# Moving row sums, split-product copies and head norms between engines, the order of the last expert loads, and one chunk across the recurrence, in a two-block float32 transformer kernel

## The chip, the cores and the metric

The kernel runs on one core of a Trainium2 chip, in one launch. The core has TensorE (PE, matmuls; its weight loads are listed as PEld), VectorE (DVE), ScalarE (ACT), GpSimd (POOL) and SyncE (SP), which here issues every transfer between HBM and the on-chip SBUF. Matmul results go to PSUM, eight banks of 512 float32 per partition. The metric is the device time of one execution in microseconds (us); lower is better.

## The reference

All tensors are float32, one sequence of 256 tokens with 1024 features. The first block (two layers of feed-forward, window attention, a gated linear recurrence and memory attention) is not touched by the change and is left out here. The second block is one hybrid layer, and then come the routed experts:

```python
x = rmsnorm(x, final_norm)                      # end of the first block
h = rms_norm(x, norm1_gain)
q, k, v, p_rwkv, p_gate = split(h @ w_in)
q, k = rms_norm(q, q_norm_gain), rms_norm(k, k_norm_gain)     # per head of 64
att = merge of three dilated window attentions over 12 heads, with a relative bias
o = wkv7_scan(...)                              # the recurrence over 8 heads of 64
o = ((o - mean(o)) * rsqrt(var(o) + GN_EPS)) * ln_w + ln_b    # per head
o = (o + bonus) * g
y_att, y_rwkv = att @ w_att_out, o @ w_rwkv_out
x = x + (gates[:D] * y_att + gates[D:] * y_rwkv) @ w_out

h = rms_norm(x, norm2_gain)
grp = softmax(h @ w_group_router + b_group_router)       # 4 groups, the best one
sel = softmax(expert logits of that group)               # 8 experts, the best 2
gates = grp_p * top_p / sum(top_p)
for each of 32 experts e, for its tokens:
    y += gate * ((silu(h @ w_gate[e]) * (h @ w_up[e])) @ w_down[e])
x = x + y
```

## The kernel before

One program is written out for each engine, slot by slot; the order of an engine's work is the order in which its program is written, and semaphores tie the engines together. There is no planner.

**Chunks.** The dense weights come as a stream of chunks of 128 x 2048 float32 (1 MB), one per slot. SP loads a chunk into one of three `raw` buffers; ScalarE's `high(q)` (L542) writes its rounded part, VectorE's `low(q)` (L690) what is left, into two rings of three. TensorE forms a product as three single-pass matmuls (type float32r) of 256 columns: high by high, high by low, low by high. A plain float32 matmul is shown as two records. `high(q + 2)` and `low(q + 2)` are issued in slot s, between the other work of that slot.

**Second block** (`second_tensor`, `second_scalar`, `second_vector`, `second_pool`; 32 slots, about 1364 to 1694 us). Slots 0 to 8 give queries, keys and values, token by token. In slot 7 the per-head norms are applied to queries and keys: VectorE makes 48 inverse roots behind `low(9)`, scales the first 128 tokens (L1607), GpSimd the other 128 (L1708); then TensorE turns queries and keys (L1249) in six groups. Slots 9 to 24 give the recurrence's inputs and the gates of the branches (bank s % 3, read by VectorE one slot later, L1568 to L1574). The attention runs in six units over the same slots: scores (L1042), softmax, GpSimd's division (L1713), turn (L1051), product with the values (L1069). In unit 5 GpSimd also multiplies the residual by the final gain and by its inverse root, 2048 elements each (L1717, L1719). In slots 15 to 17 VectorE and ScalarE mix each token with the one before (`mixed`, L1619).

The recurrence's inputs `v`, `a`, `b`, `k` are turned in slots 19, 20, 21, 22 (L1102). The recurrence `wkv()` stands ahead of slot `HELD` = 23; its matrices lie in the rings of chunks, so the chunks HELD and HELD + 1 are split only inside and behind it. It is followed by the per-head statistics of its output: a sum product (L1190), chunk 23, `head_sums` (L1083), chunk 24, `spread` (L1076), and a VectorE chain (L1663 to L1671) with one ScalarE copy (L1417) to `rwkv_split`. Chunks 25 (attention out), 26 and 27 (recurrence out) and 28 to 31 (output) follow (L1178).

**Routing** (`third_*`, about 1694 to 1728 us). TensorE turns the residual to rows (L1817), forms the logits (L1821) and the sums of the squares which ScalarE has made (L1827). VectorE makes the inverse root, the logits, and the choice of two experts (`first_top`). ScalarE scales the rows (L1945) and does the exponentials. TensorE then counts places (L1831 to L1835) and clears four output banks with a product of zeros (L1840).

**Experts** (about 1723 to 2190 us). 32 experts in 16 pairs; each has 64 places for tokens. Per pair p: gather of the tokens by a 0/1 matrix `sel` (L1849), `gate_up` for two halves of the hidden features (L1864), SiLU (L1953) and product (L2057), turn (L1870), `down` in two halves (L1902), moves of the outputs out of PSUM (L1961, L2076), and the scatter (L1882), which adds the outputs to banks 4 to 7 by the turned `gsel`, the selection times the gates (L2036, L1875). The scatter of pair p - 1 is issued in pair p. All of these are plain float32 matmuls. Each pair has four units; a unit is a gate-and-up block of 2 MB and a down block of 1 MB. Seven buffers hold the former, six the latter. SP waits for each buffer's last use and issues in the order written in `third_sync` (L1767, L1773): per turn of the loop four gate_up units, then four down units.

After the last pair VectorE adds the banks to the residual rows (L2080) and SP stores four parts (L1803). At the end GpSimd clears the block's 32 late semaphores, all engines meet, and `experts_phase` reads the highest count of tokens of an expert (`value_load`) and branches: its path for more than 64 tokens isn't taken here.

## Time and profile before

| | us |
|---|---|
| median of 3 runs | 2198.36 (2198.17 to 2201.86) |
| profiled execution | 2202.65 |
| its span | 2200.9 |

Busy time and share of the span in the profiled execution:

| engine | busy us | share | instructions |
|---|---|---|---|
| TensorE | 2089.3 | 95% | 16644 |
| weight loads | 1792.5 | 81% | 16644 |
| VectorE | 1117.3 | 51% | 1236 |
| ScalarE | 793.9 | 36% | 926 |
| GpSimd | 283.8 | 13% | 131 |

The profile shows one execution. Times of instructions are from the span's start. A matmul's end is modelled, so neighbouring matmuls overlap in the list; how fast they follow each other is read from the start of the first and of the last, or from the chain of waits. The chain is followed back from the last instruction: at each step to what released it. "issue" is time in which an engine waited for nothing that the profile shows. PEclk is the granted clock of TensorE, 1.00 for 2.4 GHz and 0.50 for 1.2 GHz.

### The profile page before, as it was taken

The numbers are of one execution on the slowest core, as the hardware profiler recorded it, in microseconds if no ns is written. First come the engines' busy times: TensorE is split into PE (matmuls) and PEld (weight loads), VectorE is DVE, ScalarE is ACT, GpSimd is POOL, SyncE is SP. The second block draws the span as 40 slices with busy tenths as digits, with TensorE's granted clock in tenths as the row PEclk, the third lists the DMA queues.
The fourth block names the chain that finished last, engine by engine and source line by source line (L and its number), as shares of the span: only waits on it lengthen the run. The fifth ranks groups of instructions, "written<-read, shape, count | busy, mean of one in ns | idle before, by whom it ended". The sixth has DMA issues, their size and how long they took to land.

```text
span 2200.9 us, 37286 instructions
## 1 busy us (share of the span) xinstructions
PE 2089.3 (95%) x16644; PEld 1792.5 (81%) x16644; DVE 1117.3 (51%) x1236; ACT 793.9 (36%) x926; POOL 283.8 (13%) x131
## 2 busy tenths in 40 slices
PE   6999999999999999999999999998969799999997
PEld 6999889999999999889999999897869344444442
DVE  6565556766556564656676546567664211111111
ACT  4443355644334344346644344546022100000000
POOL 4312111002112211211002112021000000000000
PEclk9999999999999999999999999999989899999999
DMA  6554533554555555433454554532028699999993
GB/s 232 179 190 166 174 132 115 175 190 173 181 183 192 184 190 192 154 134 116 172 190 166 181 190 156 215 106 100 19 78 344 256 427 426 425 425 424 425 426 153
DMA packets 61699, 470.69 MB, mean 214 GB/s; under 512 B 11233, under 2 KB 12385, under 8 KB 13281
## 3 DMA queue, kind: packets, MB, share of 16 engines
q1 hardware_dynamic: 61536, 468.27, 56.0%
q8 instruction: 133, 2.18, 0.4%
q14 instruction: 30, 0.24, 0.0%
HBM read 467.20 MB, written 1.05 MB: 213 GB/s over the span
## 4 chain that ended last, share of the span: by engine, by line
PE 84%; DVE 8%; ACT 4%; POOL 2%; issue 1%; DMA 0%; SPq 0%; DVEq 0%; ACTq 0%; POOLq 0%
PE psum L330 39%; PE psum L342 13%; PE psum L1864 10%; PE psum L1902 5%; PE psum L1849 3%; PE psum L1882 3%; DVE weights_low L690 2%; PE psum L1025 2%; PE psum L1178 2%; PE psum L1126 2%; ACT weights_high L542 1%; POOL probabilities L2280 1%; DVE inputs_a_low L694 1%; DVE inputs_b_low L694 1%; DVE mixed L1619 1%
## 5 line engine op out<-in xcount | busy, mean ns | idle before, releaser
L690 DVE TENSOR_TENSOR weights_low<-weights_raw,weights_high 128x2048 fp32r<-128x2048 f32 x246 | 575.1, 2341 | 328.0 <-ACT weights_high L542 327.4
L542 ACT ACTIVATE weights_high<-weights_raw 128x2048 fp32r<-128x2048 f32 x246 | 470.3, 1914 | 712.5 <-PE psum L330 461.8
L330 PE MATMUL psum<-inputs_a_high,weights_high 128*128 128x256 f32 x1744 | 502.0, 288 | 22.3 <-DVE weights_low L690 20.6
L330 PE MATMUL psum<-inputs_a_low,weights_high 128*128 128x256 f32 x1744 | 494.6, 284 | 0.0
L330 PE MATMUL psum<-inputs_a_high,weights_low 128*128 128x256 f32 x1744 | 494.4, 283 | 0.0
L330 PEld LDWEIGHTS psum<-inputs_a_high,weights_high 128*128 128x128 f32 x1744 | 335.9, 193 | 29.4 <-DVE weights_low L690 21.5
L330 PEld LDWEIGHTS psum<-inputs_a_low,weights_high 128*128 128x128 f32 x1744 | 336.0, 193 | 0.5
L330 PEld LDWEIGHTS psum<-inputs_a_high,weights_low 128*128 128x128 f32 x1744 | 335.7, 192 | 0.0
L330 PE MATMUL psum<-inputs_b_high,weights_high 128*128 128x256 f32 x896 | 256.9, 287 | 2.4 <-DVE inputs_b_low L694 2.2
L330 PE MATMUL psum<-inputs_b_low,weights_high 128*128 128x256 f32 x896 | 255.2, 285 | 0.0
L330 PE MATMUL psum<-inputs_b_high,weights_low 128*128 128x256 f32 x896 | 255.0, 285 | 0.0
L1864 PE MATMUL psum<-gate_up,gathered 128*64 128x512 f32 x1024 | 225.8, 594 | 1.4 <-DVE gathered L2052 1.4
L342 PE MATMUL psum<-hidden_high,weights_high 128*128 128x256 f32 x704 | 198.4, 282 | 1.7 <-DVE hidden_low L750 1.7
L342 PE MATMUL psum<-hidden_low,weights_high 128*128 128x256 f32 x704 | 197.8, 281 | 0.0
L342 PE MATMUL psum<-hidden_high,weights_low 128*128 128x256 f32 x704 | 197.7, 281 | 0.0
L2258 POOL TENSOR_TENSOR gate_again<-gate_silu,inverse_rms 128x512 f32<-128x512 f32 x44 | 119.5, 2715 | 572.1 <-ACT gate_silu L574 572.1
L1864 PEld LDWEIGHTS psum<-gate_up,gathered 128*64 128x64 f32 x1024 | 72.1, 137 | 140.4 <-issue 137.0
L330 PEld LDWEIGHTS psum<-inputs_b_high,weights_high 128*128 128x128 f32 x896 | 173.6, 194 | 4.2 <-DVE inputs_b_low L694 3.5
L330 PEld LDWEIGHTS psum<-inputs_b_low,weights_high 128*128 128x128 f32 x896 | 173.6, 194 | 0.1
L330 PEld LDWEIGHTS psum<-inputs_b_high,weights_low 128*128 128x128 f32 x896 | 173.6, 194 | 0.0
L342 PEld LDWEIGHTS psum<-hidden_high,weights_high 128*128 128x128 f32 x704 | 132.7, 188 | 2.4 <-issue 2.4
L342 PEld LDWEIGHTS psum<-hidden_high,weights_low 128*128 128x128 f32 x704 | 132.8, 189 | 0.0
(482 smaller groups left out, 2816.0 us busy)
## 6 DMA issues: line engine op xcount, KB each, us to landing
weights_raw<-in_stream_dram SPq DMA_DIRECT2D x245, 1024.0 KB, 4.8
gate_up<-in_experts_dram SPq DMA_DIRECT2D x64, 2048.0 KB, 18.9
down<-in_experts_dram SPq DMA_DIRECT2D x64, 1024.0 KB, 17.6
rel_bias<-in_bias_dram SPq DMA_DIRECT2D x1, 2304.0 KB, 8.0
memory_turned<-in_memT_dram SPq DMA_DIRECT2D x2, 1024.0 KB, 7.8
residual_turned<-in_xT_dram SPq DMA_DIRECT2D x1, 1024.0 KB, 7.0
out_dram<-residual SPq DMA_DIRECT2D x4, 256.0 KB, 2.1
gate_a_blocks<-in_wa_dram SPq DMA_DIRECT2D x4, 128.0 KB, 5.2
```

Of the source, the lines that this page charges most:

```text
L330: last = nc.tensor.matmul(ps[:, bank, f * SEQ:(f + 1) * SEQ], x, y, start=(k == 0 and n == 0 and f == 0), stop=(k == kt - 1 and n == 2), s ...
L342: last = nc.tensor.matmul(ps[:, 4 + d // 2, d % 2 * SEQ:(d % 2 + 1) * SEQ], x, y, start=(first and n == 0 and f == 0 and d % 2 == 0), stop ...
L542: nc.scalar.activation(t.high[:, q % NBUF, :], t.raw[:, q % NBUF, :], ACT.Copy).then_inc(m["high_done"], 1)
L690: V.tensor_tensor(t.low[:, q % NBUF, :], t.raw[:, q % NBUF, :], t.high[:, q % NBUF, :].bitcast(F32), ALU.subtract).then_inc(m["split_done" ...
L694: V.scalar_tensor_tensor(dst[1][:, k, :], src[:, k, :], gain[:, k:k + 1], dst[0][:, k, :].bitcast(F32), ALU.mult, ALU.subtract).then_inc(m ...
L1025: last = mm(ps[:, bank, h * SEQ:(h + 1) * SEQ], x, y, start=(k == 0 and n == 0 and h == 0), stop=(k == KT - 1 and n == 2), skip_group_chec ...
L1126: last = mm(ps[rows(x), n % 2 * 4 + 2 * h + half, j * w:(j + 1) * w], left(h, half, j, x), rhs, start=True, stop=True)
L1849: last = mm(psf[:, at:at + PAIR], t.xn[:, h, k * P:(k + 1) * P], t.sel[:, p % 2, h, :], start=(h == 0), stop=(h == 1))
L1864: last = mm(out, t.xgath[:, p % 2, k, e * SLOTS:(e + 1) * SLOTS], w, start=(k == 0), stop=(k == KT - 1))
L1882: last = mm(ps[:, 4 + 2 * h + n, :], t.back[:, h * P:(h + 1) * P], t.y[:, n * 512:(n + 1) * 512], start=False, stop=final)
L1902: last = mm(ps[e * SLOTS:(e + 1) * SLOTS, 2 + n, :], t.ehidT[:, half * 2 + f, e * SLOTS:(e + 1) * SLOTS], t.dn[g % DOWN_UNITS][:, w:w + 51 ...
L2258: G.tensor_tensor(t.gr[:], t.gated[:], t.r_bc[:].unsqueeze(1).to_broadcast([P, 2, SEQ]), ALU.mult).then_inc(m["gated_again"], 1)
```

## The change

In the second block `HELD` becomes 22, and `k` is turned in the same slot as `b` (21). Three chunks (22, 23, 24) are multiplied behind the recurrence. The end of the statistics chain is spread over slots 24 and 25. The head norms stand ahead of `low(9)`, all on VectorE, in four pieces. The residual's gain and inverse root are applied by VectorE in the last four slots.

In the routing ScalarE squares the turned rows out of PSUM and sums along them. The rows are written to the output banks by an identity product ahead of the routing's end, so the product of zeros goes; the last addition becomes a copy. The scaled rows are split in a high and a low part (`xn[0]`, `xn[1]`), the low part by VectorE for one half and by GpSimd for the other.

In the experts gather and scatter are single-pass matmuls of the two parts. The selection is turned without gates, the gates come to the places by a small product and are applied when ScalarE (high) and VectorE (low) move the outputs. The last pair has an order of its own, and the last eleven loads are issued in the order of use. 21 of the 32 late semaphores are cleared by GpSimd when the last down product has been issued and used, and each engine reads the token count at its end of the block.

```diff
-HELD = 23
+HELD = 22
-NATURAL_SLOT = {"v": 19, "a": 20, "b": 21, "k": 22}
+NATURAL_SLOT = {"v": 19, "a": 20, "b": 21, "k": 21}
@@ second_tensor
-            if s != HELD and s != HELD + 1:
+            if not HELD <= s <= HELD + 2:
                 evac_wait(pe, m, s)
...
-            pe.wait_ge(m["qk_scaled"], 2)
             for j in range(6):
+                if j in (0, 3):
+                    pe.wait_ge(m["qk_scaled"], 2 if j == 0 else 4)
@@ second_scalar: the Sqrt of slot 7 now stands ahead of high(q + 2); rwkv_high:
-        if s == HELD + 1:
+        if s == ATT_OUT2:
@@ second_vector
+    def qk_norms():
...
+        for at in (0, 12):
+            for h in range(TT):
+                qk = t.qk[:, h, at * HEAD:(at + 12) * HEAD].rearrange("p (h e) -> p h e", e=HEAD)
+                tt(qk, qk, S(1)[:, h * 24 + at:h * 24 + at + 12].unsqueeze(2).to_broadcast([P, 12, HEAD]), ALU.mult).then_inc(m["qk_scaled"], 1)
...
+        if s == 7:
+            qk_norms()
         if s not in (HELD - 2, HELD - 1):
             low(q + 2)
...
-        if s == HELD + 1:
+        if s == HELD + 2:
             dve.wait_ge(m["stats_turned"], 1 + 1)
...
+        if s == ATT_OUT2:
             do(tt(t.out2[:], t.out2[:], t.bonus[:], ALU.add))
...
+        if OUT2 <= s:
+            for k in (2 * (s - OUT2), 2 * (s - OUT2) + 1):
+                V.scalar_tensor_tensor(c.xT[:, k, :], c.xT[:, k, :], c.par2[:, PAR2["final"]][:, k:k + 1], t.r_mem[:], ALU.mult, ALU.mult).then_inc(m["x_gained"], 1)
@@ second_pool
-    G.tensor_tensor(qk, qk, t.qk_stats[:, 1, 24:48].unsqueeze(2).to_broadcast([P, 24, HEAD]), ALU.mult).then_inc(m["qk_scaled"], 1)
...
-            G.tensor_tensor(c.xT[:], c.xT[:], c.par2[:, PAR2["final"]].unsqueeze(2).to_broadcast([P, KT, SEQ]), ALU.mult).then_inc(m["x_gained"], 1)
-            pool.wait_ge(m["x_gained"], 1)
-            G.tensor_tensor(c.xT[:], c.xT[:], t.r_mem[:].unsqueeze(1).to_broadcast([P, KT, SEQ]), ALU.mult).then_inc(m["x_gained"], 1)
@@ third_sync
-    for p in range(PAIRS):
+    for p in range(PAIRS - 3):
...
+    for load, g in ((gate_up, 59), (down, 58), (down, 59), (gate_up, 60), (gate_up, 61), (down, 60), (down, 61), (gate_up, 62), (gate_up, 63), (down, 62), (down, 63)):
+        load(g)
@@ third_tensor
-        if k % 2:
-            pe.wait_ge(m["squares_done"], KT + k // 2 + 1)
-            for h in range(TT):
-                for f in range(2):
-                    at = f * SEQ + h * P
-                    last = mm(ps[:, 0, 128 + h * 2:130 + h * 2], t.sqx[:, k // 2, at:at + P], t.ones3[:, 0:2], start=False, stop=(k == KT - 1 and f == 1), skip_group_check=True)
+    pe.wait_ge(m["rows_copied"], 4)
+    for b in range(4):
+        mm(ps[:, 4 + b, :], c.ident[:], c.x[:, b // 2, b % 2 * 512:(b % 2 + 1) * 512], start=True, stop=False).then_inc(m["rows_in"], 1)
...
-    for b in range(4):
-        mm(ps[:, 4 + b, :], c.ident[:], t.y[:, 0:512], start=True, stop=False)
@@ gather
-                last = mm(psf[:, at:at + PAIR], t.xn[:, h, k * P:(k + 1) * P], t.sel[:, p % 2, h, :], start=(h == 0), stop=(h == 1))
+                for i, x in enumerate(t.xn):
+                    last = mm(psf[:, at:at + PAIR], x[:, h, k * P:(k + 1) * P], t.sel[:, p % 2, h, :], start=(h == 0 and i == 0), stop=(h == 1 and i == 1))
@@ turn_hidden, half 1
+                last = mm(ps[:, 1, 256:258], t.sel[:, p % 2, h, :].bitcast(F32), t.gates[:, h, 2 * p:2 * p + 2], start=(h == 0), stop=(h == 1))
@@ scatter
-                last = mm(ps[:, 4 + 2 * h + n, :], t.back[:, h * P:(h + 1) * P], t.y[:, n * 512:(n + 1) * 512], start=False, stop=final)
+                for i, y in enumerate(t.ys):
+                    last = mm(ps[:, 4 + 2 * h + n, :], t.back[:, h * P:(h + 1) * P], y[:, n * 512:(n + 1) * 512], start=False, stop=(final and i == 1))
@@ the last pair
+        if p == PAIRS - 1:
+            outputs_copied(p - 1)
+            scatter(p - 1)
+            turn_hidden(p, 0)
+            down(p, 0)
+            gate_up(p, 1)
+            turn_hidden(p, 1)
+            down(p, 1)
+            break
@@ third_scalar
-    for b in range(4):
-        act.wait_ge(m["x_ready"], 24 + b + 1)
-        A(t.sqx[:, b, :], c.xT[:, 2 * b:2 * b + 2, :].rearrange("p f q -> p (f q)"), ACT.Square).then_inc(m["squares_done"], 1)
+    for n in (0, 2, 1, 3):
+        act.wait_ge(m["x_turned"], n % 2 + 1)
+        A(t.squared[:, n, :], ps[:, 4 + n, :], ACT.Square, accum_out=t.row_sum[:, n:n + 1]).then_inc(m["row_sums"], 1)
...
+    A(t.slot_gate[:, 1, :], t.stat3[:, 0, 0:1], ACT.Exp)
...
-        A(t.y[:, 512:], ps[:, 3, :], ACT.Copy).then_inc(m["y_high"], 1)
+        for n in range(2):
+            A(t.ys[0][:, n * 512:(n + 1) * 512], ps[:, 2 + n, :], ACT.Identity, scale=t.slot_gate[:, 0, :]).then_inc(m["y_high"], 1)
@@ third_vector
+    dve.wait_ge(m["rows_in"], 4)
+    dve.wait_ge(m["rows_normed"], 2)
+    V.scalar_tensor_tensor(t.xn[1][:, 1, :], c.x[:, 1, :], t.stat3[:, 2, 1:2], t.xn[0][:, 1, :].bitcast(F32), ALU.mult, ALU.subtract).then_inc(m["rows_split"], 1)
...
+            V.scalar_tensor_tensor(t.ys[1][:, at], ps[:, 2 + n, :], t.slot_gate[:, 0, :], t.ys[0][:, at].bitcast(F32), ALU.mult, ALU.subtract).then_inc(m["y_low"], 1)
@@ third_pool
+    G.tensor_tensor(c.x[:, 0, :], c.x[:, 0, :], xn, ALU.mult).then_inc(m["row_scaled"], 1)
+    pool.wait_ge(m["row_scaled"], 1)
+    G.tensor_tensor(t.xn[1][:, 0, :], c.x[:, 0, :], t.xn[0][:, 0, :].bitcast(F32), ALU.subtract).then_inc(m["rows_split_pool"], 1)
...
+    pool.wait_ge(m["down_used"], 2 * PAIRS)
+    for s in consumed:
+        pool.sem_clear(s)
```

## Rows read from the trace of the kernel before

**Rows 1.** Waits of TensorE, 1370 to 1730 us: total us, times, longest us

```profile
PE psum L1831 <- DVE routing_assigned L2015: 10.2, 1, 10.2
PE psum L1178 <- DVE branch_gates L1574: 8.6, 1, 8.6
PE psum L1069 <- DVE probabilities_turned L1585: 5.4, 1, 5.4
PE psum L1249 <- POOL queries_keys L1708: 5.0, 1, 5.0
```

**Rows 2.** Busy times by stretch: us, PE, PEld, DVE, ACT, POOL, PEclk, DMA share, GB/s

```profile
1498.80:1503.20 4.40, 4.37 (x19) 4.04 (x20) 4.40 (x7) 1.18 (x3) 0.00 (x0) 0.50 0.25 56
...
1718.00:1735.70 17.70, 16.31 (x75) 8.28 (x75) 4.25 (x16) 0.00 (x0) 0.00 (x0) 0.89 0.00 1
...
1750.00:2150.00 400.00, 400.00 (x1973) 172.82 (x1970) 55.79 (x121) 29.51 (x69) 0.00 (x0) 1.00 1.01 425
2150.00:2165.00 15.00, 15.00 (x66) 5.26 (x66) 1.52 (x4) 0.98 (x2) 0.00 (x0) 1.00 0.91 370
```

**Rows 3.** Chain of waits over one pair of experts: start us, us, what

```profile
1992.99 3.77 PE psum L1849 x32
1996.76 7.02 PE psum L1864 x32
...
2004.37 3.44 PE psum L1882 x8
...
2008.02 7.02 PE psum L1902 x32
2015.04 6.87 PE psum L1864 x32
```

**Rows 4.** DMA issues from 1735 us: KB each, median us to landing

```profile
gate_up<-in_experts_dram SPq DMA_DIRECT2D x57, 2048.0 KB, 19.1
down<-in_experts_dram SPq DMA_DIRECT2D x58, 1024.0 KB, 17.3
```

**Rows 5.** Chain of waits, its last two pieces of work

```profile
2185.38 3.71 PE psum L1882 x8
...
2189.11 0.69 DVE residual L2080
```

**Rows 6.** Instructions of VectorE in order of time: start us, us

```profile
1413.39 1.76 DVE L1607 TENSOR_TENSOR queries_keys<-queries_keys,qk_stats 128x1536 f32<-128x1536 f32 x1
```

**Rows 7.** Instructions of VectorE, slots 15 and 16

```profile
1486.05 11.32 DVE L1619 SCALAR_TENSOR_TENSOR mixed<-rwkv_in,params,mixed 128x256 f32<-128x256 f32 x6
...
1500.90 2.45 DVE L1619 SCALAR_TENSOR_TENSOR mixed<-rwkv_in,params,mixed 128x256 f32<-128x256 f32 x6
```

**Rows 8.** Instructions of GpSimd, unit 5

```profile
1487.42 3.79 POOL L1717 TENSOR_TENSOR residual_turned<-residual_turned,params 128x2048 f32<-128x2048 f32 x1
```

**Rows 9.** Chain of waits behind the recurrence

```profile
1641.48 1.24 DVE rwkv_out L1663
...
1646.68 1.06 ACT rwkv_out_high L1417
...
1649.09 0.70 DVE branch_gates L1574
```

**Rows 10.** Chain of waits in the routing

```profile
1704.03 1.67 PE psum L1827 x8
...
1718.22 5.39 PE psum L1840 x8
1723.61 3.58 PE psum L1849 x32
```

**Rows 11.** Groups of ScalarE by shape, 1640 to 1760 us: busy us, mean ns, idle before

```profile
L1937 ACT ACTIVATE residual_squares<-residual_turned 128x512 f32<-128x512 f32 x4 | 2.5, 632 | 11.2 <-DVE residual_turned L1699 11.2
```

**Rows 12.** Chain of waits, chunks 3 to 6 and a turn of recurrence inputs

```profile
1384.12 23.04 PE psum L1025 x192
...
1540.88 0.87 PE psum L1102 x8
```

**Rows 13.** Instructions at the barrier of L2336

```profile
L2336 SPq DRAIN  x1: 7/7/7, 2192.3 to 2192.3; - x1
...
L2336 POOLq DRAIN  x1: 34/34/34, 2194.5 to 2194.5; - x1
```

More of the change, by code:

```diff
@@ L1571, in second_vector @@
             else:
-                if e == HELD - 1:
+                if e == GATES2 + 5:
                     dve.wait_ge(m["loras_ready"], 2)
@@ L1870, in turn_hidden @@
             last = nc.tensor.transpose(ps[:, half, f * P:(f + 1) * P], t.ehid[:, half, f * P:(f + 1) * P], c.ident[:])
-        last.then_inc(m["hidden_turned"], 1)
-        if half == 0:
-            pe.wait_ge(m["gated_selected"], p + 1)
-            for h in range(TT):
-                last = nc.tensor.transpose(ps[:, 0, 256 + h * P:256 + (h + 1) * P], t.gsel[:, h, :], c.ident[:])
-            last.then_inc(m["back_turned"], 1)
+        if half == 0:
+            for h in range(TT):
+                last = nc.tensor.transpose(ps[:, 0, 256 + h * P:256 + (h + 1) * P], t.sel[:, p % 2, h, :].bitcast(F32), c.ident[:])
+        else:
+            for h in range(TT):
+                last = mm(ps[:, 1, 256:258], t.sel[:, p % 2, h, :].bitcast(F32), t.gates[:, h, 2 * p:2 * p + 2], start=(h == 0), stop=(h == 1))
+        last.then_inc(m["hidden_turned"], 1)
     def scatter(p, final=False):
@@ L1984, in third_vector @@
     S = lambda i: t.stat3[:, i, :]
-    dve.wait_ge(m["sums_ready"], 9)
-    do(V.tensor_scalar(S(0), ps[:, 0, 128:132].rearrange("p (t two) -> p t two", two=2)[:, :, 0], 1.0 / D, EPS, ALU.mult, ALU.add), m["mean_ready"])
-    dve.wait_ge(m["x_turned"], 2)
-    V.tensor_copy(c.x[:, 0, 0:512], ps[:, 4, :]).then_inc(m["rows_copied"], 1)
+    for k, n in enumerate((0, 2)):
+        dve.wait_ge(m["row_sums"], k + 1)
+        V.tensor_copy(c.x[:, n // 2, 0:512], ps[:, 4 + n, :]).then_inc(m["rows_copied"], 1)
+    dve.wait_ge(m["row_sums"], 4)
+    sums = t.row_sum[:].rearrange("p (h n) -> p h n", n=2)
+    do(tt(S(0), sums[:, :, 0], sums[:, :, 1], ALU.add))
+    do(V.tensor_scalar(S(0), S(0), 1.0 / D, EPS, ALU.mult, ALU.add), m["mean_ready"])
+    V.tensor_copy(c.x[:, 0, 512:1024], ps[:, 5, :]).then_inc(m["rows_copied"], 1)
     dve.wait_ge(m["root_ready"], 13)
     inverse_root(nc, do, S(2), S(0), S(1), S(3))
-    V.tensor_copy(c.x[:, 1, 0:512], ps[:, 6, :]).then_inc(m["rows_copied"], 1)
+    dve.wait_ge(m["router_done"], 1)
     for h in range(TT):
         last = V.scalar_tensor_tensor(lg[:, h, :], ps[:, 0, h * 64:h * 64 + N_GRP + N_EXP], t.stat3[:, 2, h:h + 1], t.router_bias[:], ALU.mult, ALU.add)
-    do(last)
+    do(last, m["rms_known"])
     grp = lg[:, :, 0:N_GRP]
@@ L2030, in select @@
         do(last, m["selected"])
-    def gate_selected(p):
-        if p:
-            dve.wait_ge(m["back_turned"], p)
-        for h in range(TT):
-            last = tt(t.gsel[:, h, :].rearrange("p (e s) -> p e s", e=2), t.sel[:, p % 2, h, :].rearrange("p (e s) -> p e s", e=2),
-                      t.gates[:, h, 2 * p:2 * p + 2].unsqueeze(2).to_broadcast([P, 2, SLOTS]), ALU.mult)
-        do(last, m["gated_selected"])
     select(0)
@@ L2110, in experts_phase @@
     N = EXP_STEPS
-    gates, stream = c.t.rest, a["experts"]
+    gates, stream, rows = c.t.rest, a["experts"], c.t.out_rows
     with ExitStack() as st:
@@ L2125, in body @@
                     sp.dma_start(down_ring[:, s, :], stream[j][:, DOWN:]).then_inc(loaded[s], 16)
-            with overflowing(sp, c):
+            with overflowing(sp, c.most_sp):
                 for s in range(NSLOT):
@@ L2167, in body @@
                     down(j - 1, (s - 1) % NSLOT, q if s else q - 1)
-            with overflowing(pe, c):
+            with overflowing(pe, c.most_pe):
                 for k in range(KT):
@@ L2172, in _ @@
                         at = (k % 2) * 256 + h * P
-                        last = nc.tensor.transpose(c.ps[:, k // 2, at:at + P], c.t.xn[:, h, k * P:(k + 1) * P], c.ident[:])
+                        for i, x in enumerate(c.t.xn):
+                            last = nc.tensor.matmul(c.ps[:, k // 2, at:at + P], x[:, h, k * P:(k + 1) * P].bitcast(F32), c.ident[:], start=(i == 0), stop=(i == 1))
                 last.then_inc(m["all_turned"], 1)
@@ L2198, in add @@
                         g = gates[:, h, bass.ds(expert, 1)]
-                        last = nc.vector.scalar_tensor_tensor(c.x[:, h, at], c.ps[:, 4 + 2 * h + n, :], g, c.x[:, h, at], ALU.mult, ALU.add)
+                        last = nc.vector.scalar_tensor_tensor(rows[:, h, at], c.ps[:, 4 + 2 * h + n, :], g, rows[:, h, at], ALU.mult, ALU.add)
                 last.then_inc(m["all_summed"], 1)
@@ L2211, in body @@
                     add(j - 1, (s - 1) % NSLOT, q if s else q - 1)
-            with overflowing(dve, c):
+            with overflowing(dve, c.most_dve):
                 dve.wait_ge(m["all_turned"], 1)
@@ L2309, in first_block @@
     with ExitStack() as st:
[L2310 removed]
+        m = {n: st.enter_context(nc.semaphore(n)) for n in FIRST_SEMS + CONSUMED_SEMS + LATE_SEMS}
         with nc.Block() as block:
@@ L2332, in _ @@
                 pool_program(nc, pool, c, m)
-                third_pool(nc, pool, c, m, [m[n] for n in FIRST_SEMS])
+                third_pool(nc, pool, c, m, [m[n] for n in FIRST_SEMS], [m[n] for n in CONSUMED_SEMS])
         for n in LATE_SEMS:
```

153 lines of the change are left out of this document (79 added, 74 removed).

## The prediction

> **What bounds the kernel now.** I read the table of busy times by stretch first, then the list of what TensorE waits for, then the chain of waits. Up to about 1700 us this is a TensorE kernel: it streams split-product matmuls and stands still only at a few places. The largest four of the stretch 1370 to 1730 us are [rows 1]: 10.2 us for the routing, 8.6 us for a VectorE chain ahead of L1178, 5.4 us for a copy of turned probabilities, 5.0 us for the head norms on GpSimd. The change aims at all four.
>
> From 1735.7 us on the experts run, and here the reader should see two engines at their limit. TensorE is busy for all 400 us of the middle stretch, but the DMA share there is 1.01 at 425 GB/s [rows 2]. One pair of experts takes TensorE 28.9 us: 22.0 us from the start of the L1849 row to that of the second L1864 row, and its 6.9 us [rows 3]. It needs 12.58 MB (four units of 2.097 and of 1.049 MB [rows 4]), which at 425 GB/s is 29.6 us. So the loads are already 0.7 us per pair slower than TensorE, and only the full buffers hide it. The DMA queue stands still while it waits for the first release (0 to 1 GB/s from 1718 to 1735.7 us), and ends near 2164 us: its last 15 us move 15 x 370 GB/s = 5.5 MB, 13.1 us at the full rate [rows 2]. TensorE goes on to 2189.1 us and VectorE to 2189.8 us [rows 5].
>
> **The sum** is made against the profiled execution: 2202.65 us, span 2200.9 us. The median of the timed runs is 2198.36 us, 4.3 us less, and I take the same saving off it. The first block, to about 1364 us, isn't touched.
>
> A. *Head norms.* TensorE ends chunk 7 at 1412.9 us and waits 5.0 us for GpSimd [rows 1]. In the new order VectorE reduces the last squares by 1406.7 us, needs some 1.9 us for the small operations and ScalarE's root, and scales in four pieces of 768 elements. The 1536-element piece took 1.76 us [rows 6], so four halves are 3.5 us: done by 1412.1 us, before TensorE asks. But the sixth group of turns waits until two queries are taken, and that stands behind low(9) and low(10), 2.3 us each, the second behind ScalarE's high part, free to start at 1412.9 us. That gives 1418.0 us, and the turns end near 1418.6 instead of 1422.4 us. **Gain 3.8 us** (2 to 5).
>
> B. *The residual's gains leave GpSimd.* L1619 shows the price: six operations took 11.32 us, the next six 2.45 us [rows 7], and the slow six lie under L1717 (3.79 us from 1487.4 us) [rows 8] and its sister L1719. VectorE's copy for TensorE is queued behind them: the 5.4 us wait. TensorE also comes back at the lower of its two clocks, granted 0.50 or 1.2 GHz from 1498.8 to 1503.2 us [rows 2]. Without the two, VectorE's queue runs 1486.1 + 2.4 (six), + 0.6 + 0.2 + 0.6 to 1491.3 us for the copy, while TensorE ends its chunk at 1493.4 us: no wait. Followed on through low(18), six more, low(19) and three more, VectorE ends `mixed` at 1500.0 instead of 1507.5 us, and the ScalarE chain behind that is the same. **Gain 7.5 us** (5 to 9). The eight replacement operations of 0.4 us stand in the last four slots, where VectorE idles over 5 us ahead of L1699; 3.2 us there cost nothing. Without that cover it is 3.2 us.
>
> The Trainium skill (GPSIMD Engine Reference, Key points) says that GpSimd shares its SBUF interfaces with VectorE and collides with VectorE instructions that have two SBUF inputs. By that rule L1619 is slow under L1717, and the trace agrees (4.8 us for the longest of them). It speaks against step D, where GpSimd gets two new 1024-element operations.
>
> C. *HELD 22.* The turn of `k` follows that of `b` after chunk 21; its input is ready at 1543.5 us, chunk 21 ends at 1547.5 us. The recurrence then starts at 1550.55 instead of 1556.13 us: 5.6 us earlier, one chunk. That chunk isn't saved but comes later, under the VectorE chain behind which TensorE waits 8.6 us [rows 1] (three of its links [rows 9]). Placed after the recurrence: chunk 22 to 1626.6, head sums to 1628.2, chunk 23 to 1634.1, spread to 1635.9, chunk 24 to 1641.7, chunk 25 from 1642.4 to 1648.7 us. VectorE has low(27) and then bonus, gate, ScalarE's 1.06 us and the low part (4 x 1.2 us or so) from 1645.9 us: to 1650.8 us. Chunk 26 starts there, and did at 1656.3 us. **Gain 5.4 us** (3 to 7): what is late next is this VectorE chain, by 2.2 us.
>
> D. *Routing.* Counted from the last chunk's end, E = 1693.6 us. Gone from TensorE are the row sums, 32 records in four groups of 0.86 to 1.67 us, together 5.05 us [rows 10]. ScalarE squares the turned rows from PSUM instead (0.63 us each [rows 11], plus some 0.1 for the sum): two after E + 2.1, two after E + 5.1, done E + 6.5. A table load of 1.28 us for the root now lies open (0.9 us of it). Root E + 8.0, logits E + 9.5 instead of E + 14.9. But the identity product (L1840, 5.39 us [rows 10]) moves from after the places to here: it needs all four rows copied, E + 8.7, and ends by E + 14.5; VectorE now waits for it before its 1.25 us subtraction, with 3.8 us of top-2 behind. GpSimd's two operations (some 1.9 us each, by L1717 [rows 8]) add about 1 us. `assigned` at E + 20.8 instead of E + 22.2, places 2.4, selection 0.8: the gather starts at E + 24 instead of E + 29.8, since L1840 no longer stands between. TensorE comes to it cold, so I take 4.8 us for it instead of 3.7. **Gain 4.9 us** (1 to 8).
>
> E. *Experts.* Per pair on TensorE: the scatter becomes 8 matmuls of 512 columns in one pass; fp32 took 8 half-passes of 0.43 us, 3.44 us [rows 3], so 8 x 0.216 = 1.7 us. The gates' product adds 4 records of 0.11 = 0.4 us. The gather becomes 32 single-pass matmuls of 128 columns. The trace has none. From below 32 x 0.109 = 3.5 us (turns of that size, 8 in 0.87 us [rows 12]); from above each costs as much as the whole fp32 matmul it replaces, 3.77 / 16 = 0.236 us, so 7.5 us. Nearest is the single-pass matmul of 256 columns, 192 in 23.04 us, 0.120 us [rows 12], where the columns alone are 0.107 at full clock. I take 0.118: 3.8 us. The pair is 28.9 - 1.7 + 0.4 = 27.6 us, so TensorE gains 2.0 us per pair on the loads. The tightest load is that of down(p, 1): 16 us ahead at pair 1, used up by pair 9. From there the experts are bound by DMA: 57 x 2.097 + 58 x 1.049 = 180.4 MB [rows 4] at 425 GB/s is 424.4 us, with the start 427 us after the first release.
>
> The Trainium skill (TensorE: Matmul & The Clock Gate, LDWEIGHTS (loading the stationary operand)) gives a load as columns / 1.2 GHz, 107 ns for 128. By it the gather is an estimated 3.4 us; by the row above 3.8. Neither keeps TensorE the bound.
>
> The tail, from the last landing T: the new order puts gate_up 62 and 63 at T - 4.9, and only down 62, 63 behind. gate_up(15, 1) runs T - 4.6 to T + 2.4; SiLU, product, turns, gates, copies 2.5; down(15, 1) 3.5; the scaled moves by ScalarE and VectorE 2.1 (0.6 + 0.7 + 0.7); scatter 1.8; last copy 0.8. End T + 13.1, so 440.1 us after the first release. Before it was 2189.8 - 1735.7 = 454.1 us. **Gain 14.0 us** (9 to 17); all of it is the tail, the faster matmuls only make it reachable.
>
> F. *The end.* GpSimd clears 32 semaphores between 2192.3 and 2194.5 us [rows 13], 0.07 us each; 21 fewer are 1.45 us. The loads of the token count go under the store: I take 0.5. **Gain 2.0 us** (1 to 6).
>
> Sum: 3.8 + 7.5 + 5.4 + 4.9 + 14.0 + 2.0 = 37.6 us. Profiled 2165, median 2161 us.
>
> **Rivals.**
> 1. *The 128-column single-pass matmul isn't fast, and the kernel gets slower.* Place: the gather in every pair. At 0.236 us it is 7.5 us, the pair 31.3 us, above the 29.6 of the loads, so TensorE bounds the experts again. First pair at about 1709, 15 x 31.3 and a last pair of 30.6: 2209, minus 2.0 for F, against 2189.8. That is 17 us slower: 2216. It decides from 30.1 us per pair, a matmul of 0.197 us. For it: no such shape is in the trace, and it doubles the matmuls. Against: the 256-column row stands near what its columns need.
> 2. *The second block and the routing give half.* VectorE takes the place of GpSimd: in A it has 1.8 us more, in C its chain is late, in D it waits for TensorE and collides with GpSimd. A + B + C + D = 11 instead of 21.6 us: 2172. For it: each of the four waits is followed by another within 3 us. Against: B hangs on two operations that are simply gone.
> 3. *The tail isn't won.* If DMA runs out late or starved TensorE falls to half clock in every pair, E is 4 instead of 14: 2171. For it: 2 us of waiting per pair; against: 0.50 is seen after 5.4 us of idling [rows 2], not after 2.
> 4. *The load of the count or the code behind the branch shrinks by more*: TensorE is the last at the end by over 3 us. F would be 6: 2157.
>
> **Chances.** Forecast 0.55, rival 2 0.17, rival 3 0.13, rival 4 0.08, rival 1 0.07. The bounds of the parts seldom add up on one side; half of each together gives 2150 to 2175, and the rivals 2 and 3 together reach 2181. Range 2147 to 2186. A measurement of this kernel tells 0.2% (4.4 us) from no change: faster 0.91, same 0.02, slower 0.07.
>
> **What would show it.** A: the turns of L1249 start when chunk 7 ends. B: no L1619 operation over 0.6 us, no TensorE wait there. C: the recurrence one chunk earlier, a wait of about 2 us ahead of chunk 26. D: first gather 24 us after the last chunk, TensorE in the identity product before the places. E: the gather at 0.12 us per matmul, waits of about 2 us ahead of down(p, 1) from pair 9, DMA share 1.0 to the last landing, 13 us from there to the last copy. Wrong it is if the pair takes TensorE over 29.6 us, or if VectorE waits for GpSimd in the routing.

## The result

| | us |
|---|---|
| before, median of 4 runs | 2199.28 (2198.17 to 2201.86) |
| after, median of 4 runs | 2180.64 (2179.95 to 2182.68) |
| ratio | 0.9915, 95% interval 0.9898 to 0.9932 |
| after, profiled execution | 2180.08, span 2178.3 |

The kernel is 18.6 us faster. The direction was right and the time lies in the range, but the forecast gain of 37.6 us was twice what came. The two profiled executions differ by 22.6 us; the other 4 us are not in the kernel: the profile of before stood 3.4 us above its median, that of after 0.6 us below. Against later runs of before in other batches (medians 2200.3 to 2201.1, 7 to 9 runs each) the gain is 19.5 to 20.5 us.

Where the 22.6 us come from, step by step. "First release" is the end of gate_up(0, 0), where the DMA queue may go on; E is the first turn of the routing.

| step | forecast | read | how |
|---|---|---|---|
| A head norms | 3.8 | 2.3 | end of chunk 8: 1428.1 to 1425.8 us |
| B gains off GpSimd | 7.5 | 7.4 | `mixed` complete, less A |
| C HELD 22 | 5.4 | 5.9 | E: 1693.5 to 1677.9 us, less A and B |
| D routing | 4.9 | 0.25 | first release at E + 41.9, before E + 42.1 |
| E experts | 14.0 | 4.1 | last copy 450.1 us after the first release, before 454.1 |
| F end | 2.0 | 2.6 | last copy to the span's end: 11.1 to 8.5 us |

So three steps hold and three fall short: by 9.9 us in E, 4.65 in D, 1.5 in A. Each is read from one profile of either kernel; the end, step F, took 8.4 to 9.6 us in the profiles of the runs below, so its 2.6 us are good to 1 us only.

What TensorE waits for in the kernel after, 1370 to 1730 us (total us, times, longest us), which answers to [rows 1]:

```profile
PE psum L1835 <- DVE routing_assigned L2045: 6.8, 1, 6.8
PE psum L1157 <- DVE wkv_state L1559: 3.1, 1, 3.1
PE psum L1250 <- DVE queries_turned L1617: 3.0, 1, 3.0
PE psum L1832 <- ACT residual L1951: 3.0, 1, 3.0
PE psum L1178 <- DVE rwkv_out_low L1678: 2.4, 1, 2.4
```

The reader should see that the 5.4 us for the turned probabilities are gone, the 8.6 us are 2.4, and the 10.2 us have become 6.8 and 3.0. Every one of these is shorter; the question is what TensorE does when it comes back. Busy times by stretch of after (columns as in [rows 2]):

```profile
1417.90:1419.00 1.10, 1.08 (x5) 1.08 (x6) 1.10 (x4) 0.00 (x0) 0.00 (x0) 0.50 1.12 417
1498.80:1503.20 4.40, 2.98 (x26) 2.51 (x26) 0.39 (x1) 4.36 (x10) 0.00 (x0) 1.00 0.43 179
1699.00:1709.30 10.30, 9.36 (x42) 9.04 (x42) 2.10 (x12) 0.00 (x0) 0.00 (x0) 0.50 0.03 14
...
1750.00:2140.00 390.00, 381.00 (x1998) 179.99 (x1996) 63.67 (x137) 38.78 (x83) 0.00 (x0) 1.00 1.01 425
2150.00:2165.00 15.00, 11.31 (x56) 3.76 (x50) 2.19 (x6) 1.65 (x3) 0.00 (x0) 1.00 0.00 1
```

The second row is step B: where the clock was at 0.50 in [rows 2] it is now 1.00. The first and the third are what the forecast left out or sized too small: the lower clock behind the waits of A and D. In the fourth, TensorE is no longer busy throughout (381 of 390 us) while DMA goes on at 425 GB/s: 9 us of waits. In the last one, DMA has nothing left to do and TensorE works on. The waits in the list from 1725 us (total us, times, longest us):

```profile
PE psum L1905 <- DMA down<-in_experts_dram: 9.0, 6, 1.7
```

They stand ahead of down(8, 1) to down(13, 1): one of 0.7 us, then five of 1.6 to 1.7 us.

The chain of waits of after in the routing (start us, us, what):

```profile
1685.91 6.20 PE psum L1832 x8
...
1692.19 2.97 DVE normed_rows_low L2032
...
1698.93 0.64 PE psum L1835 x2
...
1702.19 7.11 PE psum L1851 x32
...
1710.66 9.14 PE psum L1866 x32
```

The gather starts at E + 24.3, as forecast (24). It was to take 4.8 us, took 3.58 before ([rows 10]) and takes 7.11; gate_up(0, 0) takes 9.14 instead of 7.0. In the kernel before, the clock came back up at 1721.9 us, in the middle of the identity product L1840 that stood between places and gather; the change moved exactly this product to the front. Behind it, the gather and 4 us of gate_up ran at 1.2 GHz. Busy times by stretch, of before ahead of and behind 1721.9 us, then of after inside gate_up(0, 0):

```profile
1718.20:1721.50 3.30, 3.30 (x5) 1.32 (x5) 1.71 (x9) 0.00 (x0) 0.00 (x0) 0.50 0.00 0
1722.00:1735.60 13.60, 12.21 (x69) 6.32 (x67) 2.54 (x7) 0.00 (x0) 0.00 (x0) 1.00 0.01 1
```

```profile
1710.70:1714.50 3.80, 3.80 (x10) 1.20 (x12) 0.73 (x4) 0.00 (x0) 0.00 (x0) 0.50 0.00 0
1715.00:1719.80 4.80, 4.80 (x25) 1.39 (x21) 0.00 (x0) 0.00 (x0) 0.00 (x0) 1.00 0.02 3
```

And the chain of after in the experts, from the last wait for a load to the end:

```profile
2074.51 30.59 DMA down<-in_experts_dram
...
2105.24 3.65 PE psum L1905 x16
2108.89 6.87 PE psum L1866 x32
2115.76 3.72 PE psum L1851 x32
2119.48 7.02 PE psum L1866 x32
...
2127.08 1.87 PE psum L1886 x8
...
2129.51 7.02 PE psum L1905 x32
2136.53 6.87 PE psum L1866 x32
...
2150.02 6.89 PE psum L1866 x32
...
2159.48 3.68 PE psum L1905 x16
...
2165.43 3.67 PE psum L1886 x8
2169.10 0.02 issue
2169.13 0.69 DVE output_rows L2104
```

From 2108.89 to 2136.53 is one pair, 27.64 us, as forecast (27.6); the gather is 3.72 us, 0.116 us per matmul (forecast 0.118). But after 2105.24 us no load is late any more: 44 us before the last landing (near 2149.5 us) there are 64.6 us in front of TensorE up to the last copy: its own work, and some 5 us of short waits for ScalarE and VectorE.

### The profile page after: what moved, and what is told of

Same layout as the page of the kernel before. It is cut to its first block, busy times and chain, and to the rows that moved or that the text cites. A ratio compares the mean times of both kernels' runs of the same rounds, so it can differ in the third digit from the quotient of the medians.

```text
span 2178.3 us, 37390 instructions
## 1 busy us (share of the span) xinstructions
PE 2069.9 (95%) x16676; PEld 1799.4 (83%) x16676; DVE 1123.7 (52%) x1264; ACT 804.5 (37%) x948; POOL 276.3 (13%) x129
## 3 DMA queue, kind: packets, MB, share of 16 engines
HBM read 467.20 MB, written 1.05 MB: 215 GB/s over the span
## 4 chain that ended last, share of the span: by engine, by line
PE 81%; DVE 7%; DMA 4%; ACT 4%; POOL 2%; issue 1%; SPq 0%; DVEq 0%; ACTq 0%; POOLq 0%
PE psum L330 40%; PE psum L342 13%; PE psum L1866 8%; PE psum L1905 4%; DMA down<-in_experts_dram 4%; PE psum L1851 2%; PE psum L1025 2%; DVE weights_low L690 2%; PE psum L1126 2%; PE psum L1178 2%; ACT weights_high L542 2%; PE psum L1886 1%; POOL probabilities L2316 1%; DVE inputs_a_low L694 1%; DVE inputs_b_low L694 1%
```

## Experiments

Theories at the start: T1, step E is lost because the waits for loads come too early and TensorE's own work does the rest; T2, step D is lost to the clock. Rivals: the last loads' order, or DMA's rate; late operands and collisions. All experiments are edits of the kernel after. Where a profile says more than a time, I give both.

**1. Loads in order of use** (T1)

```
+        if p >= 7:
+            for load, g in ((gate_up, 7), (down, 6), (down, 7), (gate_up, 8),
+                            (gate_up, 9), (gate_up, 10), (down, 8), (down, 9)):
+                load(4 * p + g)
+            continue
```

> Edit: from pair 7 on the loads are issued in the order in which TensorE uses them (the two units of down(p, 1) ahead of the gate_up units of the next pair), instead of four gate_up units and then four down units. Theory T1 (the end of the experts is late because the old order of the loads lets TensorE stand at down(13, 1), 44.4 us before the last landing, and leaves it 64.6 us of work with nothing to wait for): the last wait now comes later, ahead of a gate_up, the copies end some 4.3 us earlier relative to the first release (445.7 instead of 450.0 us), the last landing stays near 430 us after it. Time 4.3 us less, 2176.3. Rival (the end hangs on the order of the last eleven loads only, or on DMA's rate): 0, 2180.6.

Median 2177.56 us (ratio to before 0.9902, 0.9884 to 0.9919); the last copy comes 446.8 us after the first release, 3.3 us earlier. Waits of TensorE from 1730 us:

```profile
PE psum L1870 <- DMA gate_up<-in_experts_dram: 3.9, 2, 2.1
```

9.0 us of waits have become 3.9, late ones, as T1 says. The gain is smaller than that because each of these two waits of about 2 us is followed by a gate_up at the lower clock (8.78 and 8.42 us instead of 7.04); the six in the kernel after, of 1.7 us at most, were not.

**2. The old order of the last loads** (T1)

```
-    for p in range(PAIRS - 3): ...
-    for load, g in ((gate_up, 59), (down, 58), ...
+    for p in range(PAIRS):   # four gate_up, then four down, as before
```

> Edit: the last eleven loads go back to the order of the kernel before (four gate_up, then four down units per pair), all else as after. Theory T1: the last two pairs' order of loads matters little as it stands, since TensorE waits for no load after down(13, 1), 44 us before the last landing: the copies end within 1.5 us of the kernel after, 450 us after the first release (the last down units land with the last bytes in both orders). Rival (the order of the last loads is what step E gained): the end comes 4 us or more later, as in the kernel before, 2184 or above.

Median 2183.72 us, last copy at 453.6 us: 3.5 us later. My number was wrong, the rival's is nearer. The trace says why: there is a seventh wait, 1.67 us ahead of down(14, 1), and in the last pair down(15, 1) runs at the lower clock, 5.38 instead of 3.68 us. So 3.5 of the 4.1 us read for step E are this edit, and 1.7 of those are the clock in down(15, 1).

**3. Quarter loads** (T1, the deciding one). Behind the first six, each down unit loads only the first quarter of its columns; three quarters of these weights are left out, so the output is not the reference's. Every instruction of TensorE stays.

```
+        n = SLOT - DOWN if g < DOWN_UNITS else (SLOT - DOWN) // 4
-        sp.dma_start(t.dn[g % DOWN_UNITS][:], a["experts"][p * 4 + s][:, DOWN:])
+        sp.dma_start(t.dn[g % DOWN_UNITS][:, 0:n], a["experts"][p * 4 + s][:, DOWN:DOWN + n])
```

> Edit: of each down unit after the first six only the first quarter of its columns is loaded, the rest of the buffer keeps older weights. This leaves out part of the experts' data, so the output is another; every instruction of TensorE, VectorE and ScalarE stays. The loads of a pair fall from 12.58 to 9.44 MB, 22 us. Theory T1 (in the kernel after, TensorE's own work from the first release to the last copy is 450.1 - 9.0 = 441.1 us, and each of its six waits for down(p, 1) is added to it): no waits for DMA, 441.1 us (within 1) from the first release to the last copy, time 9 us less than after, 2171 to 2172. Rival (the waits are absorbed by slack elsewhere, the end hangs on the last landing): the last landing comes over 60 us earlier, so TensorE would have 436 us or less; or the time stays near 450.

Median 2171.31 us. Busy times by stretch:

```profile
1750.00:2140.00 390.00, 389.53 (x2044) 180.88 (x2042) 62.97 (x137) 39.82 (x86) 0.00 (x0) 1.00 0.80 318
```

No wait for DMA is left, and the last copy comes 439.8 us after the first release. That is TensorE's own work, with some 5 us of waits for ScalarE and VectorE at its end. The forecast put the end at 440.1 us *with* waits of 2 us per pair from pair 9: the two don't go together. With the 9.0 us of waits in the kernel after it is 448.8; 1.3 us more were read, for which no run gives the cause.

**4. Seven unused products in the long wait** (T2)

```
+    for _ in range(7):
+        mm(ps[:, 3, :], c.ident[:], c.xT[:, 0:2, :]..., start=True, stop=True)
     pe.wait_ge(m["assigned_ready"], 1)
```

> Edit: seven unused fp32 matmuls of 512 columns (into a bank that is free, result read by nobody) between the identity product of the rows and the places product, so TensorE works through the 6.8 us in which it waited for VectorE's routing. Nothing of the computation is left out. Theory T2 (the gain of the routing was lost because TensorE came out of that wait at its lower clock): granted clock 1.0 at the places, places product 1.2 instead of 2.4 us, gather(0) 3.7 instead of 7.1, gate_up(0, 0) 7.0 instead of 9.1, first release 6.7 us earlier: 35.1 us after the last chunk's end; time 6 to 7 us less, near 2174. Rival (the gather is slow because its operands come late or because of VectorE and GpSimd): durations unchanged, 0 to 1 us, 2180.

Median 2180.31 us: nothing. T2 in this form falls. Busy times by stretch:

```profile
1692.00:1699.00 7.00, 6.51 (x16) 2.57 (x14) 5.83 (x19) 0.31 (x1) 2.35 (x2) 1.00 1.00 415
1699.00:1701.50 2.50, 1.32 (x11) 1.21 (x11) 1.45 (x9) 0.00 (x0) 0.00 (x0) 1.00 0.33 134
1702.00:1709.00 7.00, 6.45 (x31) 6.26 (x30) 0.97 (x5) 0.00 (x0) 0.00 (x0) 0.50 0.00 0
```

The places now run at the full clock (1.3 instead of 2.4 us), but at 1701.7 us it falls again. Before that TensorE had stood for 0.8 us, worked for 1.3 us with 32 columns at a time, and stood for 1 us. The gather took 6.98 us, gate_up(0, 0) 9.78.

**5. The short waits filled too** (T2, second form)

```
-    7 products ahead of the places
+    8 ahead of the places, 1 ahead of gather(0), 1 behind gather(0)
```

> Edit: eight unused fp32 matmuls of 512 columns ahead of the places product instead of seven, one more between the places and gather(0), one more between gather(0) and gate_up(0, 0). Theory (with seven alone the clock held through the places and fell at 1701.7 us, after ten 32-column matmuls and 1 us of standing still; it is the thin stretch that costs, not only the long wait): with the thin stretch filled gather(0) takes 3.7 instead of 6.8 us and gate_up(0, 0) 7.0 instead of 9.8; the fillers add 0.9 us or so each where TensorE would have been ready. First release 35.5 to 37.5 us after the last chunk's end instead of 41.9; time 4 to 6 us less than after. Rival (the gather itself, 32 narrow matmuls with a load each, is what lowers the clock): it falls during the gather again, first release near 42, time as after.

Median 2173.33 us (ratio 0.9878, 0.9862 to 0.9893), 7.3 us less than after. The chain of waits:

```profile
1699.60 3.78 PE psum L1857 x32
...
1704.75 7.09 PE psum L1872 x32
```

The gather takes 3.78 us, gate_up(0, 0) 7.09, the first release comes 35.5 us after E, in the forecast range. With the clock kept, step D is worth 6.6 us; without, the clock took 6.4 of them. The rival (the gather itself lowers the clock) is out: in this run 32 narrow matmuls at full clock kept it.

**6. Queries taken first** (step A)

```
+        if s == 8:       # the six q_taken operations, ahead of low(q + 2)
             ...
         if s not in (HELD - 2, HELD - 1):
             low(q + 2)
```

> Edit: at slot 8 VectorE takes the turned queries ahead of the low part of chunk 10. Theory (step A fell short because q_taken stands behind low(9) and low(10), TensorE waits 3.0 us and then runs chunk 8 at the lower clock, 6.80 instead of 5.75 us): the wait ahead of L1250 falls to under 0.7 us, chunk 8 takes 5.75 us, its end comes 3.5 us earlier, all later steps too: time 3.5 us less, 2177. Rival (the low part of chunk 10, now later, is missed by TensorE in chunk 10, or a later wait absorbs it): under 1 us.

Median 2174.19 us (ratio 0.9883, 0.9866 to 0.9901), 6.5 us less than after, where 3.5 were expected. The chain of waits around chunk 8:

```profile
1414.92 0.80 DVE queries_turned L1611 x2
1415.76 0.66 PE psum L1250 x4
1416.42 5.74 PE psum L1025 x48
```

The wait is 0.2 us; 3.3 us are gained there, and 1.05 more because chunk 8 takes 5.74 instead of 6.80 us. In the routing some 0.5 us are lost again (first release at E + 42.4). Another 3.0 us appear only in the recurrence, whose code is the same. That is the subject of the next three runs.

**7. The kernel after once more**

> The kernel after, unchanged, for the same chip as the three others and for a second profile. If where the lower clock falls is fixed by the kernel, it has the same low stretches as in the first profile (1417 to 1422, 1547 to 1555, 1598 to 1613, 1684 to 1691, 1694 to 1715 us) to within 2 us and the same time, 2180.6. If it hangs on how the program stands to the chip at that moment, stretches appear, vanish or shift by 3 us and more and the span moves with them.

Median 2181.62 us. Its low stretches in the second block are those of the first profile, shifted by 1 to 2 us with all else. So the pattern is mostly the kernel's own. (Run 5 was timed beside this one and lies 8.3 us below it.) But mostly is not always: in seven further profiles whose code up to E is the same, the way from the first head turn (near 1412 us) to E took 265.1 to 265.6 us in six and 262.1 us in one, run 9 below, which had 7 us of the lower clock in and just behind the recurrence instead of 20. Two stretches of it, in the kernel after and then in run 9:

```profile
1599.00:1604.00 5.00, 2.97 (x50) 2.81 (x52) 2.86 (x7) 0.00 (x0) 0.00 (x0) 0.50 0.57 233
1548.00:1556.00 8.00, 7.09 (x187) 6.83 (x181) 5.19 (x8) 0.00 (x0) 0.00 (x0) 0.60 0.02 4
```

```profile
1599.00:1604.00 5.00, 3.56 (x64) 3.26 (x64) 2.62 (x8) 0.00 (x0) 0.00 (x0) 0.66 0.44 170
1548.00:1556.00 8.00, 6.46 (x236) 5.91 (x238) 6.37 (x10) 0.00 (x0) 0.00 (x0) 1.00 0.02 4
```

The recurrence has many waits of about 1 us. That small shifts decide behind which of them the clock is lower fits these profiles; no run moves one wait alone to show it. So 3.0 of the 6.5 us of run 6 can't be put down to its edit.

**8. Steps B and C undone, one at a time**

```
B:  -  eight V.scalar_tensor_tensor on c.xT in the last four slots
    +  two G.tensor_tensor over c.xT behind the sixth unit's probabilities
C:  -  HELD = 22, "k": 21          +  HELD = 23, "k": 22
    (and the output's norm and second half in their old slots)
```

> Edit: the residual's two gains go back to GpSimd, as two operations over 2048 elements behind the sixth unit's probabilities; the eight VectorE operations are gone. All else as after. Theory (step B): the six VectorE operations under them take 10 us or more instead of 2.4, TensorE waits again for the turned probabilities (5 us), the `mixed` input is done 7.4 us later, and so is all behind it: time 7.4 us more, 2188. Rival (the gain of B came from other edits): under 3 us more.

> Edit: the recurrence is again held behind chunk 22 (HELD 23, the turn of `k` in slot 22, the output's norm and its second half at the slots of the kernel before). All else as after. Theory (step C): the recurrence starts 5.6 us later, TensorE waits 6 us longer ahead of the second RWKV output, the last chunk ends 5.9 us later, time 2186 to 2187. If the low stretches of TensorE's clock fall on other work, as with the gains on GpSimd, where 7.4 us at the place became 3.3 us at the last chunk's end, it is between 2 and 9 us at that end: 2183 to 2190. Rival (C gave nothing, the chain behind it sets the end): under 1 us.

B undone: median 2185.62 us. VectorE, start and us for each six operations:

```profile
1483.32 11.33 DVE L1625 SCALAR_TENSOR_TENSOR mixed<-rwkv_in,params,mixed 128x256 f32<-128x256 f32 x6
...
1498.17 2.45 DVE L1625 SCALAR_TENSOR_TENSOR mixed<-rwkv_in,params,mixed 128x256 f32<-128x256 f32 x6
```

The 11.3 us of [rows 7] are back, so is TensorE's wait of 5.5 us, and `mixed` is complete 7.4 us later: the mechanism of step B is shown, to a tenth. But at E only 3.3 us of them are left, since the recurrence had 10 instead of 20 us of the lower clock.

C undone: median 2183.67 us. The wait of 8.6 us is back; E comes 5.3 us later. There, too, a part returns: in the routing the clock was low for 20 us instead of 27, and the first release came 40.4 us after E instead of 41.9.

**9. Both low parts by VectorE** (the collision in step D)

```
-    GpSimd: two operations over 1024 elements for rows 0 to 127
+    VectorE: for h in range(TT): scalar_tensor_tensor(t.xn[1][:, h, :], ...)
```

> Edit: both low parts of the normed rows are made by VectorE, two operations of 1024 elements; GpSimd's two operations are gone. All else as after. Theory (VectorE's one operation takes 2.97 us there instead of 1.25 us because GpSimd works at the same time): two operations of 1.25 us each, 2.5 us together, so `assigned` is ready 0.4 us earlier than after; the places start 20.7 us after the last chunk's end instead of 21.08; time as after within 1 us. Rival (the operation is slow for another reason, its reads of two inputs or fp32r output): 2 x 2.97 us, places at 24 us, time 3 us more.

Median 2178.26 us, 2.4 us less than after; E alone came 2.5 us earlier, by the recurrence (see 7). Instructions of VectorE:

```profile
1689.78 2.48 DVE L2032 SCALAR_TENSOR_TENSOR normed_rows_low<-residual,routing_stat,normed_rows_high 128x1024 fp32r<-128x1024 f32 x2 [3.27 <-PE psum L1832]
```

Two take 2.48 us; beside GpSimd one took 2.97. The work given to GpSimd cost VectorE more than doing it. The first release comes 41.7 us after E, 0.2 earlier. The rule of the Trainium skill that the prediction named (GPSIMD Engine Reference, Key points) has its size here: 1.7 us on a 1.24 us operation.

**10. All together**

```
order of use from pair 7; queries first; products 8, 1, 1 in the routing;
one ahead of gate_up(12, 1) and of gate_up(14, 1); two ahead of the last scatter
```

> Edit: together the order of use from pair 7, queries taken ahead of the low part, the fillers of the routing (8, 1, 1), one filler ahead of gate_up(12, 1) and gate_up(14, 1), where TensorE waited 2 us for a load and then ran the product at the lower clock, and two fillers in the 2.3 us ahead of the last scatter. Expected from the single runs: 3.3 + 3.4 (load order with the clock kept), 3.5 to 6.5 (queries), 4 to 6 (routing), 1.8 (last scatter at the full clock): 15 to 18 us less than after, 2163 to 2166. If the gains are not additive (TensorE is bound by DMA from the first release on), the load order and the fillers in the experts give nothing more: 2170.

Median 2163.78 us of 5 (ratio 0.9829, 0.9815 to 0.9842). The first release is at E + 35.6; no gate_up runs at the lower clock, but the copies end only 0.6 us earlier (446.2) than in run 1: the unused products cost what they save, and the low stretch of the end moved from the scatter to down(15, 1) (5.20 us).

```
+ three products ahead of the identity product, nine ahead of the places,
+ one in each of the two short waits behind gate_up(15, 1)
```

> Edit: the combined kernel of e7_best, with three more fillers ahead of the rows' identity product (TensorE waits 3.0 us there, then runs it at the lower clock, 6.3 us, and VectorE waits 3.6 us for it), nine instead of eight ahead of the places, and in the last pair one filler ahead of each of the two short waits behind gate_up(15, 1). Expected: identity product 3.5 us, VectorE's low part starts 2.0 us earlier (then ScalarE's scaled rows are what is late), first release 33.5 instead of 35.6 us after the last chunk's end; last down product 3.65 instead of 5.20 us. Time 3 to 3.7 us less than e7_best: 2160 to 2161. If VectorE's low part is slowed more by lying further under GpSimd's two operations, 1 us of it is lost.

Median 2161.57 us of 5 (2158.76 to 2163.24; ratio 0.9821, 0.9808 to 0.9835), 2.2 us less where 3 to 3.7 were expected. The identity product takes 3.70 us, the last down 3.65, the first release is at E + 34.2, the copies end 444.8 us after it. A part of what was lost is in the instructions of VectorE:

```profile
1683.95 1.95 DVE L2058 SCALAR_TENSOR_TENSOR normed_rows_low<-residual,routing_stat,normed_rows_high 128x1024 fp32r<-128x1024 f32 x1 [1.62 <-ACT normed_rows_high L1982]
...
1686.61 1.53 DVE L2065 TENSOR_TENSOR routing_e<-routing_e,routing_one 128x16 f32<-128x16 f32 x1
```

The low part ends 2.6 us earlier (counted from E), but now a product of 16 columns, 0.17 us elsewhere, lies beside GpSimd's second operation and takes 1.53 us: it ends at 1688.14 us, GpSimd's at 1688.10 us. Run 9's edit on top might take this away; that combination wasn't run. Two more losses are elsewhere. The way from the first head turn to E took 260.3 us instead of the 258.2 of the kernel above, with 14 us of the lower clock in and behind the recurrence instead of 10. And TensorE's wait ahead of gate_up(13, 1) was followed by the lower clock, where the same wait, of 1.82 us, had not been in the kernel above (7.09 us):

```profile
2071.09 8.78 PE L1883 MATMUL psum<-gate_up,gathered 128*64 128x512 f32 x32 [1.84 <-DMA gate_up<-in_experts_dram]
```

Both beat the kernel after, by 17 and 19 us; they do all of its arithmetic and the unused products besides.

## Why the prediction was wrong, and where it was right

**What bounds the kernel.** Right for each wait it named. Wrong in the phrase that the experts "are bound by DMA" from pair 9: loads of 427 us and TensorE's own 439.8 us (run 3) are near each other, and what is longer at the end decides.

**A. 3.8, read 2.3.** The mechanism and the time of the wait's end (1418.0 forecast, 1417.9 read) are right. Left out was the clock behind 3.0 us of waiting: 0.45 us in the four turns, 1.05 us in chunk 8. Run 6 gives both back. The prediction itself showed why the wait is there; it did not ask what VectorE's order costs.

**B. 7.5, read 7.4.** The size and the cause are right, and run 8 shows both. One sign was missed: an L1625 operation still took 1.69 us, over the 0.6 us named.

**C. 5.4, read 5.9.** Right: the recurrence one chunk earlier, the wait of 2.4 us ahead of chunk 26 (forecast 2.2), undone 5.3 us at E.

**D. 4.9, read 0.25.** The step that failed is "TensorE comes to it cold, so I take 4.8 us": 7.1 us for the gather, and the 2.1 us in gate_up(0, 0) behind it were not priced at all. The forecast moved L1840 and counted its 5.4 us as saved, not that it was the product during which the clock rose. Without the loss the step is worth 6.6 us (run 5). The VectorE operation under GpSimd was 2.97 us, not 1.25 plus about 1. The prediction had named VectorE held up by GpSimd in the routing as a sign of being wrong; the sign came, but it is not what failed: the gather still began at E + 24.3, forecast 24.

**E. 14.0, read 4.1.** The pair (27.64) and the gather's matmul (0.116) are right, the waits ahead of down(p, 1) too: 1.6 to 1.7 us each from pair 9 (2 us forecast), and one of 0.7 us in pair 8. The step that failed is the tail, "T + 13.1". It counted on from the last landing as if TensorE stood waiting for it; from the landing to the last copy it was 20.3 us. By the prediction's own numbers, TensorE needs 15 pairs of 27.6, some 21 us for the rest of the first and some 5 us beyond the last pair: about 440 us with no wait at all, and the waits come on top. Measured: 439.8 and 9.0. The order of the loads put these waits where nothing absorbed them.

**F. 2.0, read 2.6.** Right within what one profile tells. GpSimd's clears stand 0.07 us apart; 32 lay behind the last copy before, 11 do after, and the last one ends 3.2 us behind the copy instead of 4.6: the 1.45 us forecast. From there to the span's end it is 5.3 instead of 6.5 us, where 0.5 less was forecast; no run takes that part apart.

**Rivals.** Rival 3 (the tail isn't won, E = 4) gave the right size for E, for a reason that was not the one: starved TensorE did not fall to half clock in the kernel after (all six down products 3.65 us), nor did DMA run out more than 3 us late (last landing 429.8 us after the first release, forecast 427). The argument against it, that 0.50 is not seen after a wait of 2 us, fell in run 1: behind waits of 2.05 and 1.85 us it was. Rival 2's argument that each wait is followed by another holds in A and D, but not for B and C: the four steps gave 15.9 us, between its 11 and the forecast's 21.6. The time came out where the prediction put rivals 2 and 3 together, 2181 us; that it lies in the range is owed to the range's width. Rival 1 is out: 0.116 us. Rival 4 is out: F was 2.6, not 6.

The clock cost 1.5 us in A and 6.4 in D; the forecast left out 4.4 of the latter (2.3 in the gather, 2.1 in gate_up(0, 0)); in the recurrence it made 3 to 4 us of difference between runs. The Trainium skill (TensorE: Matmul & The Clock Gate, What's actually happening) puts the penalty of coming up from the lower clock under 1% of a typical kernel's span when modelling. 1% of 2180 us is 22 us, an estimate by that page. The trace of the kernel after has more: the mean granted clock is 0.981, so 0.50 was granted for some 85 us of the span; TensorE is busy in about 64 of them, and the full clock would have saved at most half of that, an estimated 32 us or 1.5%. So the trace does not bear the page's figure out here. What the forecast left out was about 6 us, 0.3%; but the gain under study was only 1% too.

## What to carry to other kernels

When a change removes a dense product that stands between two waits, ask first whether the clock rises in it, and price everything behind it at the lower clock until it does. Where two engines are within a few per cent of each other, sum each one's own work to the end, add the waits, and take the later; don't count back from the last landing. A saving ahead of a stretch full of short waits arrives with 3 or 4 us added or taken: read it at its place, and again at the end.

## What the runs showed of the hardware

- The gather's 32 products of 128 columns ran at the lower clock for 7 us without a gap and ended at it (kernel after, run 4); it rose some 4 us into the 512-column products that followed (gate_up from 1710.7, clock up at 1714.9 us; before, L1840 from 1718.0, up at 1721.9). At the full clock the same gather kept it (run 5).
- The length of a wait alone doesn't tell whether the clock falls behind it: two waits of 2.05 and 1.85 us ahead of a gate_up were followed by the lower clock (run 1), one of 1.82 us in the first combined kernel was not, and the same one, 1.84 us in the second, was.
- VectorE with two inputs in SBUF beside GpSimd: 2.97 us instead of 1.24 (1024 columns), 1.53 instead of 0.17 (16 columns).
